# Two decoder blocks on one core: the attention steps of the second mixer placed between the projection products

## The diff under test

The projection units get another order (index queries, the odd columns, index queries, A's queries, B's queries and keys, B's values last). Each step of both attentions is given a quad `f` (44 of them, four for each unit), and is issued on every engine behind that quad's products or weight split. One head of scores goes behind one quad, its probabilities are turned behind the next, its weighted values later; attention A now comes first, and its top-k rounds stand behind quads 18 to 21. The last four heads' weighted values run inside the first unit of `wo2`. Unit results are turned into the unit's own PSUM banks; the buffers that lay in `hT` move to `big` and `x`; `w_uk` is loaded earlier.

```diff
-IN2_UNITS = [(U_IN2, "aq", 0), (U_IN2 + 1, "aiq", 0), (U_IN2 + 2, "aq", 1), (U_IN2 + 3, "aiq", 1), (U_ODD, "odd", 0),
-             (U_B, "bq", 0), (U_B + 1, "bk", 0), (U_B + 2, "bv", 0), (U_B + 3, "bq", 1), (U_B + 4, "bk", 1), (U_B + 5, "bv", 1)]
+IN2_UNITS = [("aiq", 0, AIQ), ("odd", 0, None), ("aiq", 1, AIQ + BLK), ("aq", 0, 0), ("aq", 1, BLK), ("bq", 0, BQ), ("bk", 0, BK),
+             ("bq", 1, BQ + BLK), ("bk", 1, BK + BLK), ("bv", 0, BV), ("bv", 1, BV + BLK)]
+MIX = AH + BH
+LATE = 4
+S_LINE, S_UK, S_ODD, S_KEYS, S_IDX, S_VALUES = 8, (9, 10), 11, (12, 13), (14, 15, 16, 17), (18, 19)
+S_TOP = (18, 19, 20, 21)
+S_QK = [22 + i for i in range(AH + BH - LATE)] + [38 + i for i in range(LATE)]
+S_PV = [24 + i for i in range(AH)] + [40 + i for i in range(BH - LATE)]
+S_FIRST = 42
...
# TensorE
+            def index_pair(n):
+                in2_taken(pe, "aikT", 0)
+                pe.wait_ge(turn_taken, turns(2 * (n // AH)))
+                for b in range(2):
+                    in2_empty("idx", n + b)
                 for tt in range(TT):
+                    for b in range(2):
+                        half_ = slice(b * ID, (b + 1) * ID)
+                        ins = nc.tensor.matmul(T[(n + b) % 4][:, ragged[tt]], aiqT[half_, n // 2, tt * P:(tt + 1) * P],
+                                               aikT[half_, 0:keys(tt)], start=True, stop=True)
...
+            def mix_turn(i):
+                pe.wait_ge(p_ready, XH + i + 1)
+                b = in2_empty("turn", i)
+                turn_probs(T[b], mix_prob[i % 2]).then_inc(tf[b], 1)
...
+            def attention(f):
+                k, j = f // 4, f % 4
+                if j == 1 and k - 1 in TURNED:
+                    turn_unit(k - 1)
+                if f == S_LINE:
+                    bias_line()
+                if f in S_UK:
+                    for b in range(2):
+                        turn_uk(2 * (f - S_UK[0]) + b)
+                if f == S_ODD:
+                    turn_odd()
+                if f in S_KEYS:
+                    for b in range(2):
+                        head_keys(2 * (f - S_KEYS[0]) + b)
+                if f in S_IDX:
+                    for n in (0, 2):
+                        index_pair(4 * (f - S_IDX[0]) + n)
+                if f in S_VALUES:
+                    for b in range(2):
+                        head_values(2 * (f - S_VALUES[0]) + b)
+                if f in S_QK:
+                    scores(S_QK.index(f))
+                if f - 1 in S_QK:
+                    mix_turn(S_QK.index(f - 1))
+                if f in S_PV:
+                    mix_weighted(S_PV.index(f))
...
# VectorE, for quad f = 4 * k + j
+                for j in range(4):
+                    attention_before(4 * k + j)      # odd_out, biased scores, unit_out
+                    lo(4 * unit, j, ODD if unit == U_ODD else 4 * BLK)
+                    attention_after(4 * k + j)       # index sums, two top-k rounds, scale_probs, mixed
+                    if 4 * k + j == S_FIRST:
+                        down_first("wo2")
```

More of the change, by code:

```diff
@@ L103 @@
 U_IN2 = U_DN1 + FC // 4
-U_ODD = U_IN2 + 4
-U_B = U_ODD + 1
-U_WO2 = U_B + 6
+U_ODD = U_IN2 + 1
+U_WO2 = U_IN2 + 11
 U_UP2 = U_WO2 + 4
@@ L115 @@
 E_IN2 = E_UP1 + 2 * FB
-E_ODD = E_IN2 + 4
-E_B = E_ODD + 1
-E_UP2 = E_B + 6
+E_ODD = E_IN2 + 1
+E_UP2 = E_IN2 + 11
 X_WOUT = 0
@@ L140, in nth, with _in2_banks @@
     return 2 * n + tt + 1
+IN2_UNITS = [("aiq", 0, AIQ), ("odd", 0, None), ("aiq", 1, AIQ + BLK), ("aq", 0, 0), ("aq", 1, BLK), ("bq", 0, BQ), ("bk", 0, BK),
+             ("bq", 1, BQ + BLK), ("bk", 1, BK + BLK), ("bv", 0, BV), ("bv", 1, BV + BLK)]
+TURNED = [k for k, (_kind, _, _) in enumerate(IN2_UNITS) if _kind not in ("odd", "bv")]
+MIX = AH + BH
[5 more added lines that the diff above has]
+S_FIRST = 42
+def _in2_banks():
+    order = [("line", 0, 3)] + [("ukT", b, b) for b in range(4)] + [("ckvT", 0, 0), ("aikT", 0, 1), ("cumT", 0, 2)]
+    order += [("keys", b, b) for b in range(4)] + [("idx", n, n % 4) for n in range(IH)] + [("values", b, b) for b in range(4)]
+    for f in range(S_QK[0], 4 * len(IN2_UNITS)):
+        order += [("qk", i, i % 2) for i in range(MIX) if S_QK[i] == f]
+        order += [("turn", i, 2) for i in range(MIX) if S_QK[i] == f - 1]
+        order += [("pv", i, 3) for i in range(MIX - LATE) if S_PV[i] == f]
+    order += [("pv", MIX - LATE + b, b) for b in range(4)]
+    use, n = {}, [0] * 4
+    for name, i, b in order:
+        use[name, i] = (b, n[b])
+        n[b] += 1
+    return use, tuple(n)
+IN2_USE, IN2_TOTAL = _in2_banks()
 T_PLAN = [("params0", (0, 0, 1, 0)), (N_MEM, (2,) * 4), ("params", (1, 1, 0, 0)), ("kv", (1, 1, 0, 0)), (N_X, (2,) * 4),
           ("dt", (0, 0, 1, 1)), ("ssd", (4 * GROUPS, 4 * GROUPS, 2 * GROUPS, 2 * GROUPS)), (N_H1, (1,) * 4),
-          ("xa", (3, 3, 2, 2)), (N_H2, (1,) * 4), ("up1", (FB,) * 4), (N_1, (1,) * 4), ("in2", (5, 5, 5, 4)),
-          ("line", (0, 0, 0, 1)), ("ukT", (1,) * 4), ("keys", (1,) * 4), ("idx", (4,) * 4), ("values", (1,) * 4), ("fox", (4,) * 4), ("dsa", (4,) * 4),
+          ("xa", (3, 3, 2, 2)), (N_H2, (1,) * 4), ("up1", (FB,) * 4), (N_1, (1,) * 4), ("in2", IN2_TOTAL),
           (N_2, (1,) * 4), ("up2", (FB,) * 4), ("end", (0,) * 4)]
@@ L270, in program @@
         probT = [u[:, 1024 + 512 * k:1024 + 512 * (k + 1)] for k in range(2)]
[L273 to L277, removed]
+        aiqT = big[:, 0:2048].rearrange(bank2, t=L)
+        a_vals = big[:, 0:2048].rearrange("p (a n) -> p a n", a=TT)
+        bv = big[:, 0:2048].rearrange("p (a n) -> p a n", a=TT)
+        w_uk = big[:, 2048:4096].rearrange("p (h r) -> p h r", h=AH)
+        w_uv = big[:, 2048:4096].rearrange("p (h c d) -> p h c d", h=AH, c=2)
+        bkT = big[:, 2048:4096].rearrange(bank2, t=L)
+        a_keysT = big[:, 4096:6144].rearrange("p (h s) -> p h s", h=AH)
+        skew = big[:, 6144:8192].rearrange("p (h s) -> p h s", h=AH)
+        w_ukT = big[:, 8192:10240].rearrange("p (h c d) -> p h c d", h=AH, c=2)
+        rl = [big[:, 8192 + 512 * k:8192 + 512 * k + P + L] for k in range(4)]
+        mix_prob = [big[:, 8192 + 512 * k:8192 + 512 * (k + 1)].rearrange("p (a s) -> p a s", a=TT) for k in range(2)]
+        mix_probT = [big[:, 9216 + 512 * (h % 2):9216 + 512 * (h % 2) + L + P] for h in range(AH)]
+        mix_probT += [big[:, 4096 + 512 * h:4096 + 512 * h + L + P] for h in range(BH)]
         ckv = big[:, 10240:10752].rearrange("p (a r) -> p a r", a=TT)
+        score = big[:, 10240:10752].rearrange("p (a s) -> p a s", a=TT)
         ckvT = big[:, 10752:11264].rearrange(bank2, t=L)
[L280 to L287, removed]
+        aqT = x[:, 0:2048].rearrange(bank2, t=L)
+        bqT = x[:, 2048:4096].rearrange(bank2, t=L)
         mixT = x[:, :].rearrange(bank2, t=L)
@@ L404, in split_count, with in2_full, in2_taken, in2_bank @@
             return 8 * t_idx(n) + 4 * tt + at + 1
+        def in2_full(engine, name, i):
+            b, n = IN2_USE[name, i]
+            engine.wait_ge(tf[b], TB["in2"][b] + n + 1)
+        def in2_taken(engine, name, i):
+            b, n = IN2_USE[name, i]
+            engine.wait_ge(te[b], TB["in2"][b] + n + 1)
+        def in2_bank(name, i):
+            return IN2_USE[name, i][0]
+        def turns(k):
+            return 2 * sum(t <= k for t in TURNED)
         def x_count(k, tt, nb):
@@ L503, in _ @@
             load_down("dn1")
[L504 to L514, removed]
+            for k, (kind, _, c) in enumerate(IN2_UNITS):
+                if kind != "odd":
+                    load_up(4 * (U_IN2 + k), w_in2, c, BLK)
+                    continue
+                for j in range(4):
+                    sp.wait_ge(lo_ready, 4 * U_ODD - 3 + j)
+                    for c0, n, at in ((AKV, RANK, 0), (AIK, ID + IH, RANK), (BF, BH, RANK + ID + IH)):
+                        sp.dma_start(quad(raw, j, ODD)[:, :, at:at + n], w_in2[:, 4 * j:4 * j + 4, c0:c0 + n])\
+                            .then_inc(odd_landed[j], 16)
             load_down("wo2")
@@ L968, in _, with unit_evac @@
             after_down(U_IN2, N_P3, N_1, 3, "norm1_g_2", 0)
[L971 to L983, removed]
+            def unit_evac(k):
+                kind, half_, _ = IN2_UNITS[k]
+                q, pair = 4 * (U_IN2 + k), k % 2
+                if k in TURNED:
+                    if turns(k - 2):
+                        act.wait_ge(turned, turns(k - 2))
+                    evac(q, pair, u2[:, pair], N_1)
@@ L996, in _ @@
[L996 to L1008, removed]
@@ L1009, in _ @@
-            for b in range(4):
-                act.wait_ge(tf[b], TB["values"][b] + 1)
-                nc.scalar.activation(a_vals[:, b // 2, (b % 2) * BLK:(b % 2 + 1) * BLK], T[b][:, :], ACT.Copy).then_inc(te[b], 1)
-            for name, k0 in (("fox", 0), ("dsa", BH)):
-                for h in range(AH + 1):
-                    if h < AH:
-                        act.wait_ge(s_max, XH + k0 + h + 1)
```

(262 more changed lines are left out.)

210 lines of the change are left out of this document (67 added, 143 removed).

## The computation

```python
proj = rmsnorm(x, norm1_g) @ w_in            # 2048 x 5464
aq, akv, aiq, aik, aiw, bq, bk, bv, bf = split(proj)
c_kv = rmsnorm(akv, kv_norm_g)
# attention A (8 heads): 16 index heads score every key, the best 64 per query are kept
dots  = einsum('bthd,bsd->bths', aiq, aik) * 64 ** -0.5
score = einsum('bth,bths->bts', aiw * 16 ** -0.5, relu(dots)); score = where(causal, score, -inf)
logits_a = (aq @ w_uk) @ c_kv * 128 ** -0.5 + t5_bias     # on the chosen keys only
o_a = softmax(logits_a) @ c_kv @ w_uv
# attention B (8 heads): causal, with a decay from cumulated gates
logits_b = bq @ bk * 128 ** -0.5 + cum[t] - cum[s]
o_b = softmax(logits_b) @ bv
x = x + concat(o_a, o_b) @ w_o
```

## The kernel as it stood

| | |
|---|---|
| Time, median of 3 | 2794.28 us (2793.83 to 2795.62) |
| Span of the profiled execution | 2793.0 us |
| TensorE busy | 2731.4 us, 98% |
| VectorE busy | 1628.5 us, 58% |
| ScalarE busy | 1336.6 us, 48% |
| GpSimd busy | 155.3 us, 6% |
| Mean granted TensorE clock | 0.986 of full speed |

### Its profile

How to read it: one execution, slowest core, us unless ns; L and a number is a source line. 1 busy time by engine, 2 the same in 40 slices (tenths; PEclk the granted TensorE clock), 3 DMA queues, 4 the chain that set the end, 5 groups by cost and what they waited for, 6 DMA issues and landing times. The chain is left out here.

```text
span 2793.0 us, 35293 instructions
## 1 busy us (share of the span) xinstructions
PE 2731.4 (98%) x12905; PEld 2268.1 (81%) x12905; DVE 1628.5 (58%) x1919; ACT 1336.6 (48%) x1571; POOL 155.3 (6%) x115
## 2 busy tenths in 40 slices
PE   7999999999989999999999999998999999999998
PEld 6788888878878888888888888866888888888886
DVE  4677777765476555555644555455465555555444
ACT  5555555444466444445444454443364445444443
POOL 1211111210000000000000010000000000000000
PEclk9999999999999999999999999997999999999999
DMA  7555555536544555555555566540555555555552
GB/s 244 181 181 180 183 193 183 183 130 256 194 167 156 189 183 187 189 180 188 203 190 189 181 210 206 193 138 19 188 175 191 180 186 189 180 187 203 190 190 102
DMA packets 222832, 505.42 MB, mean 181 GB/s; under 512 B 15234, under 2 KB 51122, under 8 KB 202026
## 3 DMA queue, kind: packets, MB, share of 16 engines
q1 hardware_dynamic: 218778, 479.98, 51.1%
q0 software_dynamic: 3984, 24.50, 2.5%
HBM read 499.12 MB, written 5.32 MB: 181 GB/s over the span
## 5 line engine op out<-in xcount | busy, mean ns | idle before, releaser
L1515 DVE TENSOR_TENSOR w_lo<-raw,w_hi 128x2048 fp32r<-128x2048 f32 (+2 forms) x468 | 1038.9, 2224 | 943.1 <-ACT w_hi L654 941.3
L654 ACT ACTIVATE w_hi<-raw 128x2048 fp32r<-128x2048 f32 (+2 forms) x468 | 868.6, 1859 | 1141.5 <-PE PB L1050 747.6
L1048 PE MATMUL PB<-w_hi,hT_hi 128*128 128x512 f32 (+3 forms) x2624 | 1008.2, 384 | 7.2 <-DVE hT_lo L1544 6.3
L1050 PE MATMUL PB<-w_hi,hT_lo 128*128 128x512 f32 (+3 forms) x2624 | 994.8, 379 | 0.0
L1049 PE MATMUL PB<-w_lo,hT_hi 128*128 128x512 f32 (+3 forms) x2624 | 994.7, 379 | 0.0
L1048 PEld LDWEIGHTS PB<-w_hi,hT_hi 128*128 128x128 f32 x2624 | 494.7, 189 | 102.6 <-DVE hT_lo L1544 11.8
L1050 PEld LDWEIGHTS PB<-w_hi,hT_lo 128*128 128x128 f32 x2624 | 494.4, 188 | 92.1
L1049 PEld LDWEIGHTS PB<-w_lo,hT_hi 128*128 128x128 f32 x2624 | 494.9, 189 | 89.2 <-issue 1.7
L1095 PE MATMUL PB<-w_hi,hT_hi 128*128 128x512 f32 x560 | 158.2, 392 | 6.1 <-issue 4.5
L1095 PE MATMUL PB<-w_lo,hT_hi 128*128 128x512 f32 x560 | 157.4, 391 | 0.0
L1095 PE MATMUL PB<-w_hi,hT_lo 128*128 128x512 f32 x560 | 157.4, 391 | 0.0
(11 more groups left out here) (258 smaller groups left out, 1614.8 us busy)
## 6 DMA issues: line engine op xcount, KB each, us to landing
raw<-in_ffn_w_up_dram SPq DMA_DIRECT2D x88, 1024.0 KB, 5.1
raw<-in_w_up_dram SPq DMA_DIRECT2D x88, 1024.0 KB, 5.0
raw<-in_ssd_w_in_dram SPq DMA_DIRECT2D x64, 1024.0 KB, 5.3
raw<-in_ffn_w_down_dram SPq DMA_DIRECT2D x44, 1024.0 KB, 4.8
raw<-in_w_down_dram SPq DMA_DIRECT2D x44, 1024.0 KB, 4.9
raw<-in_w_in_dram SPq DMA_DIRECT2D x40, 1024.0 KB, 5.0
raw<-in_ssd_w_out_dram SPq DMA_DIRECT2D x32, 1024.0 KB, 4.8
raw<-in_ssd_w_in_dram SPq DMA_DIRECT2D x64, 256.0 KB, 3.2
```

The costliest lines, as they stand in the source:

```text
L654: nc.scalar.activation(dst, src, ACT.Copy).then_inc(hi_ready, 1)
L1048: nc.tensor.matmul(o, h, wh[:, c, :], start=(j == first and c == 0), stop=False)
L1050: ins = nc.tensor.matmul(o, l, wh[:, c, :], start=False, stop=(j == last and c == 3))
L1515: V.tensor_tensor(dst, src, h.bitcast(F32), ALU.subtract).then_inc(lo_ready, 1)
```

## Expected

TensorE's work at full clock was taken to set the time: 66 us of work, 4 us of returns and 2 us of stalls made 104.5 us about 71, so 2794.3 - 33.5 = 2760.8; predicted 2760 us, range 2746 to 2774.

## On the chip

Change in run time: -1.3%.

The kernel after takes 2757.3 us (2756.12 to 2759.72), the kernel before 2794.9 us beside it: a ratio of 0.9867 with a 95% interval of 0.9856 to 0.9879, so 37.6 us less. The profiled execution after took 2759.72 us, its span is 2758.1 us. TensorE's mean granted clock rose from 0.986 to 0.995.

A forecast was written before the change was run, and what follows sets the result against it.

The forecast's parts named there:

- TensorE's work stays, the waits go, so count the work at full clock.: Between last projection and output projection: steps behind quads of projection products fill the waits; 104.5 us become about 71.
- returns to the projection: TensorE going back to projection products after an inserted step: about 0.1 us each, 4 us over some 40 insertions.
- The heads: Sixteen attention heads on TensorE: 17 instructions each, at 0.141 us per instruction at full clock, cost 38.5 us.
- Keys, index products and values: TensorE work in the stretch: keys 8.2 us, 64 index products 9 us, values 7.6 us in 16 passes.
- the alternating order of two half-height heads: Index products of two half-height heads now alternate on TensorE, which may give a little back; no size given.
- Stalls around the top-k rounds: An allowance of 2 us, though VectorE was said to have room for splitting and head work.
- VectorE had room: A quad's 2.29 us splitting plus some 2.5 us per head stays below the quad's 5.4 and head's 2.4 us together.
- TensorE runs a chain of small steps, each waiting for ScalarE or VectorE.: The 104.5 us stretch before: partly half clock (0.50 granted), and at full clock only 8.20 of 10 us busy.
- The other side: Each probability transpose waits for softmax behind VectorE's splitting, about 3 us for 16 heads; about 2805 us; slower 0.04.

## Looking back

### Why the prediction was right

The main cause: with its steps between the projection products, TensorE never runs out of work, so neither the waits of the attention chains nor the half clock that they brought are left. The stretch from the end of the last projection to the output projection took 104.5 us before; the output projection now starts 38.0 us earlier (1913.48 us instead of 1951.44), and TensorE works through both attentions at a granted clock of 1.00. With attention B alone put back behind the projections, and everything else as changed, the kernel took 2784.2 us instead of 2757.3: 26.9 us of the 37.6 us.

- **"TensorE's work stays, the waits go, so count the work at full clock."** Right. The prediction left 71 us of the 104.5: 66 of work, 4 of returns to the projection, 2 of stalls, which make 72. Distances on the trace give 62.0, 4.2 and 0, together 66.2 us. The returns were sized well, from 0.48 us for the first product against 0.39 for the others.
- **The heads, 38.5 us.** Measured 40.8, but not alike: 17.6 us for the eight of A and 23.2 for B, whose scores cost more. One price for both, 0.141 us a product read in attention A, was 1.6 us too dear for A and 4.0 too cheap for B; that the sum came near is in part luck.
- **Keys, index products and values, 24.8 us.** This was the mis-sized term: they took 18.6 us. The 64 index products were set at 9 us and took 6.0; their 9.5 us before were the pace of ScalarE waiting for VectorE's sums, 0.85 us a head. The keys were set at 8.2 us and took 6.5; in the kernel before, their first 2.7 us ran partly at half clock (granted 0.52 and 0.62 from 1852 to 1856 us). The values were priced at the rate of the bias line, another kind of product, at 7.6 us and took 6.1. The prediction put a possible gain down to the alternating order of two half-height heads; with the order undone the kernel took 2757.2 us, so the order is worth nothing that the time shows.
- **Stalls around the top-k rounds, 2 us.** None: no wait of TensorE is recorded from 1625 us to the output projection. VectorE had room, as argued.
- **"TensorE runs a chain of small steps, each waiting for ScalarE or VectorE."** Half right, and the more instructive half was wrong. The recorded waits before sum to 11.6 us only. In attention B a head took 5.56 us with no idle time at all at a granted clock of 0.50: there TensorE bounded the kernel, at 1.2 GHz. Ten spare products (512 columns each, read by nobody) in two short gaps at B's start kept the clock at 1.00 through B's scores and made the kernel before 13.8 us faster, 2780.5 us. With B behind the projections in the changed kernel, nineteen spare products gave back 14 to 16 us of the 26.9. The prediction named the half clock and did not size it; the sum came out because work counted at full clock drops waits and half clock alike.
- **The other side, a stall of 3 us for each softmax.** It did not come. A head's scores go behind one quad and its turning behind the next, a whole quad of products later, and TensorE waited for none of the sixteen.

On the clock, the traces show falls behind waits: to 0.50 behind an idle 1.16 us at B's start in the kernel before, and behind 3.25 us with B put back. Not every such wait had one: in attention A of the kernel before, idle times of 1.22 and 1.49 us left the clock at 1.00. The Trainium skill ("TensorE: Matmul & The Clock Gate", section "HAM oscillation — how this bites in real kernels") describes a matmul kernel whose groups of products are parted by DMA waits and which falls back to half clock at each of them, and advises to restructure the loop. The trace agrees that the falls came behind waits, here for other engines and not for DMA, and that arranging the work without gaps held the clock at 1.00.

What stays open: how the 37.6 us divide exactly between clock and waits. The two tests with spare products put the clock's part in attention B at 14 to 16 us, net of the spare work. Half clock covers about 48 of the 104.5 us before (1852 to 1856 and 1883 to 1927); if the 45 us in which TensorE was busy there shrink as a head of B does, from 5.56 to 3.24 us, the clock's whole part is some 19 us, which is an estimate. No run put attention A or the steps before both back, so that their share of the gain comes from their place is read from the traces and not shown by a run.

### What to carry to other kernels

When a stage of small dependent steps stands beside a stage of dense products on the same engine, issue one step behind each block of products, with the reader of its result a whole block later; the buffers must first be made to allow it, here by moving them out of the tensor that the products read. Price such a change by the engine's own work at full clock, and read each step's price where that engine, not its neighbours, sets the pace. If the steps can't be moved, look at the granted clock in their stretch: a few spare products in the gap where it falls may be worth more than shortening the chain.

### What the hardware showed unexpectedly

- **Half clock without waits.** In the kernel before, the granted clock stood at 0.50 from about 1883 to 1927 us. From 1885 to 1917, in attention B, no idle time of TensorE is recorded, and still it stayed. It returned to 1.00 in the first scores of attention A, behind waits of 1.25 and 0.87 us; and with B put back behind the projections, in the fourteen spare products. Being without gaps was not enough to bring it back; what is enough was not tested.
- **Scores with an 8-row second product are dearer.** At full clock, the eight score instructions of a head took 1.31 us in attention A (1800.95 to 1802.26, both products of 128 rows) and 2.06 us in B (1909.76 to 1911.82 in the run with spare products, a 128-row and an 8-row product in turn), for the same columns. Why was not tested.
- **64-row products were cheaper than 128-row ones here.** Without alternating, the 64 index instructions took 6.45 us by distances between starts, 0.10 us each, against 0.16 us (10.29 us for 64) for the 128-row scores of A with the same columns. The scores are also added up in pairs and the index products are not; the two were not separated.
- **GpSimd beside a VectorE split.** With B behind the projections, its second row of decay sums took 3.05 us instead of the 0.91 of the rows behind it, without the spare products and with them, while VectorE ran a 2.29 us split of weights that began just after it. The row ended at 1894.15 us, 0.1 us ahead of TensorE's second scores. The Trainium skill ("GPSIMD Engine Reference", section "1. Specifications") says that GpSimd's SBUF interfaces are shared with VectorE and contend with instructions of two SBUF inputs. The split has two (`raw` and `w_hi`), and these numbers agree; no run took the split away. Timeline of the run with B put back:

```profile
1891.10 3.05 POOL L671 TENSOR_SCALAR vb<-misc,ident 8x256 f32<-8x256 f32 x1 [220.73 <-PE T L1542]
1891.15 2.29 DVE L1619 TENSOR_TENSOR w_lo<-raw,w_hi 128x2048 fp32r<-128x2048 f32 x1 [1.80 <-ACT w_hi L689]
```
